# Expert layer of a two-layer trunk: gathered rows against whole tables streamed through dense products

## The edit

Both expert tables are streamed whole, in 128 tiles of 128 experts each (512 KB), by SyncE into a ring of 6 buffers; GpSimd gathers nothing. First all 16 choices run, then TensorE computes the hidden value of every expert for every token (`hiddens`), and ScalarE the Gelu of them, two tiles at a time, into `acts` (128 x 128 x 256 values). For each token a 128x128 matrix of weights is made as a product of two one-hot matrices that VectorE writes (`weigh`) and TensorE multiplies (`spread_weights`), four tokens to a bank; VectorE multiplies it into `acts` (`multiply`). Last, TensorE multiplies `acts` by all of `v` (`outputs`). The key scores of later heads follow the choices by `chosen_at`. The layer loop is unrolled by Python. The host lays `peer_u` out with the model dimension on partitions.

```diff
-        with nc.Fori(0, DEPTH) as l:
+        for l in range(DEPTH):
...
     def chosen_at(t, h):
-    if t == 0:
-        return max(1, 2 * h)
-    return min(2 * h + 3, 2 * PEER_HEADS)
+    return 4 * h + 2 * t + 2
...
+                    def load_experts(n):                       # SyncE
+                        if n == 0:
+                            sp.wait_ge(x_added, 4)
+                        elif n == 3:
+                            sp.wait_ge(h_ready, 2 * T)
+                        elif n >= RING:
+                            sp.wait_ge(ring_used, n - RING + 1)
+                        if n < NI:
+                            of = a["peer_u"][L, n].rearrange("l p m -> (l p) m")
+                        else:
+                            of = a["peer_v"][L, (n - NI) * P:(n - NI + 1) * P, :].rearrange("l e d -> (l e) d")
+                        sp.dma_start(ring[n % RING], of).then_inc(ring_landed[n % RING], 16)
...
-                    def gather(table, ring, landed, used, b, k, n):    # GpSimd
-                        gate(pool, "pool", used, n + 1)
-                        at = idx_cur[:, b * GROUP + k:b * GROUP + k + 1]
-                        pool.indirect_dma_start(ring[:, k, :], None, table,
-                                                bass.IndirectOffsetOnAxis(ap=at, axis=0)).then_inc(landed[k], 16)
...
+                    def gelus(n):                              # ScalarE
+                        act.wait_ge(ring_used, 2 * n + 2)
+                        act.activation(acts[:, 2 * n:2 * n + 2, :],
+                                       bank[n % 2][:, :].rearrange("p (i s) -> p i s", i=2), ACT.Gelu)\
+                           .then_inc(pair_act, 1)
...
+                    def weigh(g):                              # VectorE
+                        t, q = g * TOKS // P, g * TOKS % P
+                        if g == 0:
+                            dve.wait_ge(picksT_ready, 2)
+                        elif g >= 2:
+                            dve.wait_ge(spread, g - 1)
+                        for i in range(TOKS):
+                            ts(cols_hot[g % 2][:, i, :], iota_j[:, :], picksT[:, t, 1, q + i:q + i + 1], None,
+                               ALU.is_equal).then_inc(cols_hot_ready, 1)
+                        for i in range(TOKS):
+                            ts(rows_hot[g % 2][:, i, :], iota_j[:, :], picksT[:, t, 0, q + i:q + i + 1],
+                                     picksT[:, t, 2, q + i:q + i + 1], ALU.is_equal, ALU.mult)\
+                                .then_inc(rows_hot_ready, 1)
+                    def multiply(g):
+                        toks = slice(g * TOKS, (g + 1) * TOKS)
+                        dve.wait_ge(spread, g + 1)
+                        if g == 0:
+                            dve.wait_ge(pair_act, PAIRS)
+                        tt(acts[:, :, toks],
+                           bank[g % SCATTER_BANKS][:, :].rearrange("p (q i) -> p i q", q=TOKS),
+                           acts[:, :, toks], ALU.mult).then_inc(acts_ready, 1)
...
+                    for h in range(PEER_HEADS):
+                        for t in range(T):
+                            choose(t, h)
+                    normalise()
+                    weigh(0)
+                    for g in range(NGROUPS):
+                        if g + 1 < NGROUPS:
+                            weigh(g + 1)
+                        multiply(g)
+                    for t in range(T):
+                        finish(t)
...
+                    def hiddens(i):                            # TensorE
+                        ring_wait(i)
+                        if i % 2 == 0 and i >= 4:
+                            pe.wait_ge(pair_act, i // 2 - 1)
+                        tile = ring[i % RING].rearrange("p (k e) -> p k e", k=KC)
+                        for k in range(KC):
+                            ins = mm(bank[i // 2 % 2][:, i % 2 * SEQ:(i % 2 + 1) * SEQ], tile[:, k, :], hT3[:, k, :],
+                                     start=(k == 0), stop=(k == KC - 1))
+                        ins.then_inc(ring_used, 1)
+                    def spread_weights(g):
+                        ...
+                        for q in range(TOKS):
+                            ins = mm(bank[g % SCATTER_BANKS][:, q * P:(q + 1) * P], cols_hot[g % 2][:, q, :],
+                                     rows_hot[g % 2][:, q, :], start=True, stop=True)
+                        ins.then_inc(spread, 1)
+                    def outputs(i):
+                        ring_wait(NI + i)
+                        for t in range(T):
+                            for c in range(2):
+                                ins = mm(bank[4 + 2 * t + c][:, :], acts[:, i, t * P:(t + 1) * P],
+                                         ring[(NI + i) % RING][:, c * 512:(c + 1) * 512],
+                                         start=(i == 0), stop=(i == NI - 1))
+                        ins.then_inc(ring_used, 1)
...
+                    for h in range(2, PEER_HEADS):
+                        queries(h)
+                        key_scores(h)
+                    pe.wait_ge(picked, 2)
+                    for i in range(NI):
+                        hiddens(i)
+                    turn_picks()
+                    for g in range(NGROUPS):
+                        spread_weights(g)
+                    pe.wait_ge(acts_ready, NGROUPS)
+                    for i in range(NI):
+                        outputs(i)
```

More of the change, by code:

```diff
@@ L22 @@
 TOPK, PEER_HEADS, PEER_KEYS = 16, 8, 128
-GROUP = 8
-RING = GROUP
-NIDX = 3
+RING = 6
+TOKS = 4
+SCATTER_BANKS = 4
+CHOICE_AT = 40
 NSA_HEADS = 8
@@ L88, in build_trunk @@
     N_IN = a["w_in"].shape[2]
-    N_EXPERTS = a["peer_u"].shape[1]
     T = SEQ // P
@@ L93, in build_trunk @@
     NCH = SEQ // HD
[L94 to L98, removed]
+    NI = PEER_KEYS
+    PAIRS = NI // 2
+    NGROUPS = SEQ // TOKS
     with ExitStack() as ctx:
@@ L117, in build_trunk @@
         gain = sb("gain", D)
-        tok = sb("tok", T * D)
         hT = sb("hT", KC * SEQ)
-        mixT = sb("mixT", KC * SEQ)
-        wring = sb("wring", 2 * KC * 512)
-        scratch = sb("scratch", 16384)
+        arena = sb("arena", NI * SEQ)
+        scratch, wring = arena[:, 0:16384], arena[:, 16384:24576]
+        nsa, mixT, tok = arena[:, 24576:28536], arena[:, 28536:30584], arena[:, 30584:32632]
         work = sb("work", 9 * 512)
-        nsa = sb("nsa", 3960)
         conv = sb("conv", 2 * (SEQ + TAPS - 1) + 1024)
@@ L136, in build_trunk @@
         restart = sb("restart", SEQ)
-        iota_j = sb("iota_j", TOPK)
+        iota_j = sb("iota_j", P)
         any_cmp = sb("any_cmp", T)
@@ L146, in build_trunk @@
         stat = sb("stat", 96)
[L147 to L153, removed]
         bank = [ctx.enter_context(nc.psum_tensor(f"bank{i}", [P, 512], F32)) for i in range(8)]
@@ L179, in build_trunk @@
         ST = cut(scratch, 15880, 2, P)
-        u_ring = cut(scratch, 0, RING, D)
-        v_ring = cut(scratch, RING * D, RING, D)
+        acts = cut(arena, 0, NI, SEQ)
+        ring = [cut(mod, i * D, D) for i in range(5)] + [gain[:, :]]
         lw, cum, pcum, pinv, aa, gg, kk, tmp, keff = (cut(work, i * 512, 2, SEQ) for i in range(9))
@@ L208, in build_trunk @@
         probT = [cut(tok, 1024 + i * 512, 512) for i in range(2)]
[L210 to L221, removed]
+        topv = cut(work, 0, 2, TOPK)
+        topi = cut(work, 32, 2, TOPK).bitcast(U32)
+        topf = cut(work, 64, 2, TOPK)
+        best = cut(work, 96, TOPK)
+        besti = cut(work, 112, TOPK).bitcast(U32)
+        pos_f = cut(work, 128, 2, TOPK)
+        pos_i = cut(work, 160, 2, TOPK).bitcast(I32)
+        left = cut(work, 192, 2, P)
+        left2 = work[:, 448:704]
+        cand = cut(work, 704, TOPK, TOPK)
+        onehot = cut(work, 960, 2, TOPK, TOPK)
+        picks = cut(work, 1472, T, 3, PEER_HEADS * TOPK)
+        wexp = picks[:, :, 2, :].rearrange("p t (h k) -> p t h k", k=TOPK)
+        picksT = cut(work, 2240, T, 3, P)
+        rows_hot = [cut(work, 3008 + i * TOKS * P, TOKS, P) for i in range(2)]
+        cols_hot = [cut(conv, 512 + i * TOKS * P, TOKS, P) for i in range(2)]
         peer_k = cut(conv, 0, 2, P)
@@ L224, in build_trunk @@
         peer_q = [cut(nsa, i * 512, 2, SEQ) for i in range(2)]
-        diag = [cut(nsa, 1024 + i * P, P) for i in range(2)]
-        yg = cut(conv, 512, D)
+        yg = cut(work, 0, D)
         def sem(name):
             return ctx.enter_context(nc.semaphore(name))
-        u_landed = [sem(f"u_landed{i}") for i in range(RING)]
-        v_landed = [sem(f"v_landed{i}") for i in range(RING)]
         x_in, c_in, consts, c_done, pe_setup, act_setup, dve_setup = map(sem, (
@@ L277, in build_trunk @@
             "kT_psum", "kT_ready", "q_ready", "keys_scored", "picked"))
[L278 to L281, removed]
+        wexp_in, wexp_exp, picks_ready, picks_psum, picksT_ready = map(lsem, (
```

(195 more changed lines are left out.)

## What the kernel has to compute

```python
def _peer(h, wq, k1, k2, u, v):            # for chunks hc of 128 tokens
    q = (hc @ wq).reshape(128, 8, 256)
    s1 = einsum('chd,nd->chn', q[..., :128], k1)
    s2 = einsum('chd,nd->chn', q[..., 128:], k2)
    v1, i1 = top_k(s1, 16)
    v2, i2 = top_k(s2, 16)
    cand = (v1[..., :, None] + v2[..., None, :]).reshape(128, 8, 256)
    sc, ci = top_k(cand, 16)
    e = i1[ci // 16] * 128 + i2[ci % 16]   # taken along the last axis
    gw = softmax(sc, axis=-1)
    hid = einsum('chkd,cd->chk', u[e], hc)
    act = gelu(hid, approximate=False) * gw
    return einsum('chk,chkd->cd', act, v[e])
```

## Baseline

| | |
|---|---|
| median of 3 runs | 2265.15 us (2257.58 to 2267.21) |
| span of the profiled execution | 2268.1 us |
| mean granted TensorE clock | 0.939 |
| busy, share of span: PE, DVE, ACT, POOL | 76%, 59%, 20%, 59% |
| moved by DMA | 646.76 MB, 285 GB/s over the span |
| of that by indirect DMA (software queue) | 536.94 MB, 64.0% of the 16 engines' span |

### Its profile

How to read it: one execution, slowest core, us unless ns; L and a number is a source line. 1 busy time by engine, 2 the same in 40 slices (tenths; PEclk the granted TensorE clock), 3 DMA queues, 4 the chain that set the end, 5 groups by cost and what they waited for, 6 DMA issues and landing times. The chain is left out here.

```text
span 2268.1 us, 21276 instructions
## 1 busy us (share of the span) xinstructions
PE 1731.4 (76%) x5835; PEld 922.0 (41%) x5841; DVE 1336.2 (59%) x2904; ACT 449.7 (20%) x1032; POOL 1339.2 (59%) x1324
## 2 busy tenths in 40 slices
PE   5969986788866666777679799868878666667766
PEld 3867744344322222222258676544333222222222
DVE  4684557778885444444256655587788754434443
ACT  1122321212212111111202222311221221111111
POOL 2391004777777777777515900057777777777774
PEclk9978988999999999999979699989999999999999
DMA  8830217999999999999787302379999999999997
GB/s 304 308 121 1 75 59 257 355 348 372 348 361 348 346 375 358 361 375 371 286 285 279 121 1 75 117 261 349 361 353 365 337 357 346 353 336 381 376 352 273
DMA packets 210038, 646.76 MB, mean 285 GB/s; under 512 B 19012, under 2 KB 30624, under 8 KB 209952
## 3 DMA queue, kind: packets, MB, share of 16 engines
q0 software_dynamic: 147456, 536.94, 64.0%
q1 hardware_dynamic: 62496, 108.78, 13.5%
HBM read 644.59 MB, written 1.05 MB: 285 GB/s over the span
## 5 line engine op out<-in xcount | busy, mean ns | idle before, releaser
L1715 PE MATMUL bank<-scratch,nsa 128*128 128x512 f32 x2048 | 1017.1, 628 | 412.1 <-DMA scratch<-in_peer_v_dram,idx_cur 355.2
L1221 DVE CUSTOM_DVE_ANT_0 scratch<-scratch,tok 128x1024 f32<-128x1024 f32 x512 | 616.4, 1226 | 503.7 <-DMA scratch<-in_peer_u_dram,idx_cur 496.4
L1715 PEld LDWEIGHTS bank<-scratch,nsa 128*128 128x128 f32 x2048 | 366.4, 195 | 1054.3 <-issue 552.0
L522 POOL DMA_INDIRECT scratch<-in_peer_u_dram,idx_cur x512 | 554.5, 1083 | 208.3 <-issue 117.9
L522 POOL DMA_INDIRECT scratch<-in_peer_v_dram,idx_cur x512 | 570.4, 1114 | 156.1 <-issue 137.8
L800 ACT ACTIVATE nsa<-ident,act_w 128x128 f32<-128x128 f32 x512 | 205.4, 402 | 1076.8 <-PE bank L1715 1049.5
L528 POOL COPY idx_cur<-idx_all 128x8 int32 (+1 forms) x64 | 20.9, 326 | 359.3 <-DVEq L1204 359.2
L1321 PE MATMUL bank<-hT,wring 128*128 128x256 f32 x640 | 142.2, 384 | 0.0
L1321 PEld LDWEIGHTS bank<-hT,wring 128*128 128x128 f32 x640 | 123.3, 193 | 18.0 <-issue 1.0
L514 POOL TENSOR_TENSOR conv<-conv 128x512 f32<-128x512 f32 x62 | 87.1, 1405 | 4.9
L507 POOL TENSOR_TENSOR conv<-conv 128x512 f32<-128x512 f32 x2 | 2.5, 1266 | 143.5 <-ACT conv L613 143.5
(11 more groups left out here) (316 smaller groups left out, 1696.6 us busy)
## 6 DMA issues: line engine op xcount, KB each, us to landing
wring<-in_ada_w_dram SPq DMA_DIRECT2D x24, 1024.0 KB, 7.3
scratch<-in_ada_w_dram SPq DMA_DIRECT2D x24, 1024.0 KB, 11.5
wring<-in_w_in_dram SPq DMA_DIRECT2D x20, 1024.0 KB, 7.3
wring<-in_w_out_dram SPq DMA_DIRECT2D x8, 1024.0 KB, 6.2
wring<-in_peer_wq_dram SPq DMA_DIRECT2D x8, 1024.0 KB, 6.1
scratch<-in_peer_u_dram,idx_cur POOLq DMA_INDIRECT x512, 6.2
scratch<-in_peer_v_dram,idx_cur POOLq DMA_INDIRECT x512, 6.2
scratch<-in_peer_wq_dram SPq DMA_DIRECT2D x4, 1024.0 KB, 7.5
```

The lines of the kernel that those rows point to most:

```text
L522: pool.indirect_dma_start(ring[:, k, :], None, table, bass.IndirectOffsetOnAxis(ap=at, axis=0)).then_inc(landed[k], 16)
L1221: dve.tensor_tensor_reduce(out=row, in0=row, in1=tok3[:, t, :], scale=1.0, scalar=0.0, op0=ALU.mult, op1=ALU.add, accum_out=hid[:, b * GRO ...
L1715: ins = mm(bank[2 * t + c][:, :], diag[k % 2], v_ring[:, k, c * 512:(c + 1) * 512], start=False, stop=False, skip_group_check=True)
```

## On the chip

The edit cost 29.5% of the run time.

The changed kernel takes 2942.97 us (median; 2940.34 to 2946.59), 1.295 times the 2266.18 us of the kernel before that was timed beside it; the 95% interval of the ratio is 1.2893 to 1.3008. It is slower by 677 us, and the time lies far outside the forecast range.

The account below looks back on a forecast made before the run. TensorE was to bound the dense parts and VectorE the spreading; terms summed to 696 us against 789 us per layer, 93 us less, and with 5 us added per layer 2265 - 176 = 2089 us, range 2015 to 2215.

Parts of the forecast that it names:

- these at 247 us: Expert stage, per layer, outside the dense products: choices 68 us, first one-hot rows 6 us, spreading 167 us, last sums 6 us.
- The step that failed: Dense products, per layer: 1,024 hidden matmuls at 0.221 us make 226 us; 512 output matmuls at 0.436 us make 223 us.
- The old stage was taken as 789 us: Expert stage of the kernel before: about 789 us of each of two layers, from the first choice at 351 us to 1140.
- an allowance of 5 us: Expert stage: 5 us added per layer for first tiles and clock.
- TensorE, not DMA, was to bound both dense parts: Hidden products and outputs: tables need 67 MB in 226 us, 297 GB/s, under the 350 reached, so TensorE should bound.
- The choices: 68 us before the dense products start: Start of the expert stage: dense products start some 68 us in; the other eight choices, 9.3 us each, hide under them.
- Spreading: 167 us bound by VectorE, and 6 us to get there: Between hidden products and outputs: 6 us for turning picks and first one-hot rows, then 64 groups of 2.6 us, 167 us.
- two terms called soft: Uncertain terms; the one named, the spread's strided product, could take up to twice 0.69 us, 44 us per layer.
- The strongest way to slower: Dense products: clock falls to 0.82, 449 us of matmul become 548 us per layer, ending near 2285 us; slower overall given 0.07.
- The bytes: 268 MB of a layer's gathers halved: Expert rows: a layer gathers 268 MB before and streams two tables of 67 MB after, halving the bytes.

## Looking back

### Why the prediction was wrong

The change makes the kernel slower, 2942.97 us against 2266.18 us, because its dense products are twice as dear on TensorE as the forecast held: 884 us per layer of unbroken TensorE time (444 us hidden, 440 us output, by its busy time) against 449 us forecast. That is more than the 773 us that the whole old expert stage took in the first layer. The new stage takes 1,115 us from the first choice to the last sums, 342 us more: 111 us are dense products beyond the old 773, and 231 us are the choices, the spread and the last sums, which now run one after another. The forecast had these at 247 us, so they are not the miss.

- **The step that failed: 1,024 hidden products per layer priced at 0.221 us and 512 output products at 0.436 us.** The two unit times were taken from rows of the kernel before: a row of 32 records in 7.07 us, another of 36 in 15.69 us. They are the times of a record, and a float32 product of the program is two records. The profile before said so. Its row of 32 records is one call of `query_products`, whose code issues 2 x 8 = 16 products, and the page listed 2,048 records of `v` products (line 1715) where 512 gathers of two halves make 1,024. The forecast took its prices from the trace and its counts from the code without checking one against the other. At two records a product its terms become 452 us and 446 us; the trace shows 444 and 440 us.

```profile
L1715 PE MATMUL bank<-scratch,nsa 128*128 128x512 f32 x2048 | 1017.1, 628 | 412.1 <-DMA scratch<-in_peer_v_dram,idx_cur 355.2
...
L522 POOL DMA_INDIRECT scratch<-in_peer_v_dram,idx_cur x512 | 570.4, 1114 | 156.1 <-issue 137.8
```

- **How much of the miss that is.** The measured terms exceed the forecast ones by 884 - 449 = 435 us per layer, 870 us in all; the forecast of 2089 us becomes 2959 us, 16 us from the measurement. That closeness is partly luck, as two smaller errors offset each other. The old stage was taken as 789 us, to the end of a stretch at 1140 us, but its last sums ended at 1124.3 us: it took 773 us in the first layer and 783 us in the second, so 22 us too much were counted as saved. And the new stages took 1,115 us in each layer where the forecast with the measured dense terms has 1,136 us, 42 us less in all: the spread was 15 us shorter and an allowance of 5 us was not needed. Outside the expert stages the two kernels differ by 3 us (713 against 710 us).
- **That these products set the time is shown from four sides.** With their operands read as bfloat16, with the same tiles streamed in the same order, a product was one record and the kernel took 1835.18 us, 0.8069 of before. With six tiles loaded per layer and used again instead of the stream it took 2943.91 us, no different. With half the hidden products left out it took 2501.16 us, 0.431 us for each product. With the spread of weights cut to one group of 64 it took 2642.45 us, still slower than the kernel before.
- **The cost of float32.** The bfloat16 product of 256 columns took 0.114 us, the float32 one 0.434 us, 3.8 times as much. The Trainium skill, page "FP8 and Floating Point Precision", section "TensorE Precision Notes", says that true fp32 takes four passes through the array. The ratio of 3.8 agrees with that; the trace shows no passes, only two records a product, each 0.217 us against 0.114 us for the one bfloat16 record.
- **TensorE, not DMA, was to bound both dense parts.** Right, and more so than thought: the stream ran at 151 and 144 GB/s, half of the 297 GB/s that the forecast asked of it.
- **The choices: 68 us before the dense products start.** Right, and by the way that was forecast: from the first choice at 353.9 us to the first dense product at 422.0 us it is 68 us, and the last key scores (line 1632) waited for the first picks of the eighth choice. VectorE was busy 73 us under the hidden products, about eight choices of 9.3 us: the other eight.

```profile
353.91 0.29 DVE L1106 MAX8 work<-bank 128x8 f32<-128x128 f32 x1
...
421.08 1.13 PE L1632 MATMUL bank<-conv,arena 128*128 128x128 f32 x8 [2.57 <-DVE work L1110]
422.04 8.33 PE L1657 MATMUL bank<-hT,mod 128*128 128x256 f32 x30
```

- **Spreading: 167 us bound by VectorE, and 6 us to get there.** Right in what bounds it and 15 us too long: 158 us for both. A group of four tokens took 2.40 us from start to start, not 2.6. Of two terms called soft one was named, a product with strides that might take twice 0.69 us. That did not come about: its 128 products took 87.9 us, 0.687 us each.
- **The strongest way to slower: a granted clock that falls to 0.82 under unbroken dense work.** It did not happen: the clock stood at 1.00 in both dense stretches of the first layer and at 1.00 and 0.99 in those of the second, so the kernel is slower at full clock. The row that 0.82 was taken from, the stretch from 1250 to 1400 us of the kernel before, did not show that either. It is a mean: the clock stood at 0.60 where TensorE was busy 19.6 of 30 us, and at 1.00 where it was busy all 30 us.

```profile
1280.00:1310.00 30.00, 19.59 (x116) 16.13 (x117) 12.29 (x28) 5.73 (x12) 24.31 (x20) 0.60 0.00 1
...
1340.00:1370.00 30.00, 30.00 (x220) 24.66 (x218) 17.57 (x39) 11.37 (x37) 0.00 (x0) 1.00 0.00 1
```

- **The bytes: 268 MB of a layer's gathers halved.** Right, though the product written for it, 512 x 2 x 0.5 MB, counts both layers; one layer gathers 256 x 2 x 0.524 MB = 268 MB. But fewer bytes relieve only a limit that no longer set the time. The old kernel fetched 256 expert rows per token, of `u` and `v` together, and waited for them: over both layers VectorE 496 us for `u` rows and TensorE 355 us for `v` rows. The new one computes all 16,384 hidden values for every token, and its floor is that arithmetic.

### What to carry to other kernels

Before a unit time from a trace is multiplied by a count from the code, count the records of a known loop: here one call of 16 products showed 32, and that factor of two was nearly the whole miss. When a sparse gather is replaced by dense products, set the TensorE time of the dense form against the time of the whole old stage first: if it is larger by itself, as 884 against 773 us here, neither fewer bytes nor overlap can win. The type of the operands decided this exchange: with operands truncated to bfloat16 and nothing else moved, the same dense form went from 1.295 to 0.807 of the time before. Read a mean granted clock in shorter stretches before it is put down to dense work: the 0.82 here came from stretches in which TensorE sat partly idle.

### What the hardware showed that was not expected

The stream of whole 512 KB tiles reached 409 GB/s in the full slices of the bfloat16 run, one tile every 1.28 us, where the gather of 4 KB rows in the kernel before stood at 350 GB/s with its DMA engines 94% busy. By the counts of the queues both moved 144 packets for 512 KB, so the size of the packets does not explain it; the cause stays open. A VectorE product of 512 elements that reads a bank and reads and writes the activations with a stride took 0.687 us, no more than the 0.69 us of the old kernel's product from a bank. In three of the other runs the same instruction took 0.743 to 0.757 us, but with half the hidden products left out a group still took 2.40 us from start to start, as in the changed kernel: the durations overlap, and the longer ones cost nothing. Operands read as every second bfloat16 element ran at 0.114 us for 256 columns, so the stride did not take back the gain.
